# A new order of the attention work on three engines, and two weight subtractions per layer moved to GpSimd

## The edit

The call lists of TensorE, ScalarE and VectorE in the attention stretch of both layers are put in another order; the calls stay the same, apart from two weight subtractions per layer (chunks 18 and 20, of `w_out`), which GpSimd now makes after its last rotation. VectorE waits for GpSimd's count at the place in its list and then raises `lo_ready`.

```diff
@@ -174,6 +174,7 @@
         raw_loaded = [sem(f"raw_loaded{j}") for j in range(RING)]
         hi_ready = sem("hi_ready")
         lo_ready = sem("lo_ready")
+        pool_lo = sem("pool_lo")
         used = sem("used")
         half_ready = sem("half_ready")
         z_rows = [sem(f"z_rows{r}") for r in range(RT)]
@@ -541,6 +542,12 @@
                         rotate(src, [gain_c[:, r, g, :] for g in gains], [gain_s[:, r, g, :] for g in gains], 8,
                                scale=(l * 4 + s + 1, hrs[:, s % 2, r, :].unsqueeze(2).to_broadcast([P, 8, HD])),
                                last=(r == 1))
+                for i in (18, 20):
+                    j = i % RING
+                    eng.wait_ge(hi_ready, l * CHUNKS1 + i + 1)
+                    eng.tensor_tensor(wlo[j][:, :], raw[j][:, :], whi[j][:, :].bitcast(F32), ALU.subtract)\
+                       .then_inc(pool_lo, 1)
+
 
             eng.wait_ge(gain_free, 4)
             pool(eng.memset(index[:, 0:48], 0.0))
@@ -952,21 +959,22 @@
                 three.act = hT
                 first_product(t0, l * 3)
                 row_product(1, 0, 0); row_product(1, 0, 1); row_product(1, 1, 0); row_product(1, 1, 1)
-                row_product(2, 0, 0); row_product(2, 0, 1); row_product(2, 1, 0); row_product(2, 1, 1)
-                row_product(3, 0, 0); turn_heads(0, 0); row_product(3, 0, 1); turn_heads(1, 0); turn_heads(0, 1)
-                row_product(3, 1, 0); index_scores(l, 0); index_scores(l, 1); index_scores(l, 2)
-                index_scores(l, 3); row_product(3, 1, 1); turn_heads(2, 0); index_scores(l, 4); turn_heads(2, 1)
-                index_scores(l, 5); row_product(4, 0, 0); group_scores(0); row_product(4, 0, 1)
-                row_product(4, 1, 0); row_product(4, 1, 1); row_product(5, 0, 0); row_product(5, 0, 1)
-                turn_heads(3, 0); row_product(5, 1, 0); row_product(5, 1, 1); turn_heads(3, 1); group_turn(0)
-                turn_heads(4, 0); turn_heads(4, 1); row_product(6, 0, 0); group_scores(1); group_values(0)
-                row_product(6, 0, 1); row_product(6, 1, 0); row_product(6, 1, 1); group_turn(1)
-                turn_heads(5, 0); turn_heads(5, 1); group_values(1); group_scores(2); row_product(7, 0, 0)
-                row_product(7, 0, 1); row_product(7, 1, 0); group_turn(2); row_product(7, 1, 1); group_scores(3)
-                mix_turn(0, 0); mix_turn(0, 1); group_values(2); out_product(0, 0, 0); out_product(0, 0, 1)
-                group_turn(3); group_values(3); out_product(1, 0, 0); out_product(1, 0, 1); mix_turn(1, 0)
-                mix_turn(1, 1); out_product(0, 1, 0); out_product(0, 1, 1); out_product(1, 1, 0)
-                turn_part(l * 3 + 2, 0, 0); turn_part(l * 3 + 2, 0, 1); out_product(1, 1, 1)
+                row_product(2, 0, 0); row_product(2, 0, 1); turn_heads(0, 0); turn_heads(0, 1)
+                row_product(2, 1, 0); turn_heads(1, 0); row_product(2, 1, 1); index_scores(l, 0)
+                index_scores(l, 1); row_product(3, 0, 0); row_product(3, 0, 1); row_product(3, 1, 0)
+                row_product(3, 1, 1); row_product(4, 0, 0); index_scores(l, 2); index_scores(l, 3)
+                index_scores(l, 4); turn_heads(2, 0); index_scores(l, 5); turn_heads(2, 1); row_product(4, 0, 1)
+                group_scores(0); row_product(4, 1, 0); row_product(4, 1, 1); row_product(5, 0, 0)
+                row_product(5, 0, 1); row_product(5, 1, 0); turn_heads(3, 0); group_turn(0); turn_heads(3, 1)
+                row_product(5, 1, 1); group_values(0); turn_heads(4, 0); turn_heads(4, 1); row_product(6, 0, 0)
+                group_scores(1); row_product(6, 0, 1); row_product(6, 1, 0); row_product(6, 1, 1)
+                row_product(7, 0, 0); group_turn(1); turn_heads(5, 0); turn_heads(5, 1); row_product(7, 0, 1)
+                group_scores(2); row_product(7, 1, 0); row_product(7, 1, 1); group_values(1); group_turn(2)
+                group_scores(3); group_values(2); mix_turn(0, 0); mix_turn(0, 1); group_turn(3)
+                out_product(0, 0, 0); group_values(3); out_product(0, 0, 1); out_product(1, 0, 0)
+                mix_turn(1, 0); mix_turn(1, 1); out_product(1, 0, 1); out_product(0, 1, 0); out_product(0, 1, 1)
+                out_product(1, 1, 0); turn_part(l * 3 + 2, 0, 0); turn_part(l * 3 + 2, 0, 1)
+                out_product(1, 1, 1)
                 three.act = hT
                 eng.wait_ge(turned_lo, l * 12 + 10)
                 ffn(t0, FFN1, l, l * 3 + 2, lambda r: eng.wait_ge(out_added, l * 4 + 3 + r), l * 3 + 3)
@@ -1392,25 +1400,24 @@
                 if l == 0:
                     norm_stats()
                 eng.wait_ge(rs_ready, 2 * l + 1)
-                hi(1, 0); copy_z(l, 0, 0); hi(1, 1); copy_z(l, 0, 1); hi(2, 0); lambda_exp(l); copy_z(l, 1, 0)
-                hi(2, 1); copy_z(l, 1, 1); hi(3, 0); hi(3, 1); copy_z(l, 2, 0); square_heads(l, 0, 0)
-                copy_z(l, 2, 1); square_heads(l, 0, 1); scale_heads(l, 0); hi(4, 0); heads_copy(l, 0, 0)
-                hi(4, 1); heads_copy(l, 1, 0); heads_copy(l, 0, 1); copy_z(l, 3, 0); index_relu(l, 0)
-                index_relu(l, 1); index_relu(l, 2); index_relu(l, 3); square_heads(l, 1, 0); copy_z(l, 3, 1)
-                square_heads(l, 1, 1); heads_copy(l, 2, 0); index_relu(l, 4); index_relu(l, 5)
-                scale_heads(l, 1); heads_copy(l, 2, 1); hi(5, 0); hi(5, 1); copy_z(l, 4, 0)
-                square_heads(l, 2, 0); copy_z(l, 4, 1); square_heads(l, 2, 1); scale_heads(l, 2)
-                attend_exp(A + 0, 0, (0,)); heads_copy(l, 3, 0); hi(6, 0); hi(6, 1); copy_z(l, 5, 0)
-                attend_exp(A + 0, 0, (1, 2)); square_heads(l, 3, 0); heads_copy(l, 3, 1); copy_z(l, 5, 1)
-                square_heads(l, 3, 1); attend_copy(A + 0, 0); attend_copy(A + 0, 1); heads_copy(l, 4, 0)
-                heads_copy(l, 4, 1); scale_heads(l, 3); attend_exp(A + 1, 1); hi(7, 0); copy_z(l, 6, 0)
-                hi(7, 1); copy_z(l, 6, 1); blend_copy(A + 1); heads_copy(l, 5, 0); heads_copy(l, 5, 1)
-                split_hi(t0, 17); diff_stats(l, 1); attend_exp(A + 2, 0, in_bank=False); split_hi(t0, 18)
-                attend_copy(A + 2, 0); attend_copy(A + 2, 1); copy_z(l, 7, 0); copy_z(l, 7, 1)
-                turned_hi_copy(l * 3 + 1, mixT, halves=(0,)); attend_exp(A + 3, 1); split_hi(t0, 19)
-                blend_copy(A + 3); split_hi(t0, 20); diff_stats(l, 3)
-                turned_hi_copy(l * 3 + 1, mixT, halves=(1,)); split_hi(t0, FFN1)
-                turned_hi_copy(l * 3 + 2, hT, halves=(0,)); split_hi(t0, FFN1 + 1)
+                hi(1, 0); hi(1, 1); copy_z(l, 0, 0); copy_z(l, 0, 1); hi(2, 0); lambda_exp(l); hi(2, 1)
+                copy_z(l, 1, 0); copy_z(l, 1, 1); hi(3, 0); hi(3, 1); heads_copy(l, 0, 0); heads_copy(l, 0, 1)
+                copy_z(l, 2, 0); square_heads(l, 0, 0); heads_copy(l, 1, 0); hi(4, 0); index_relu(l, 0)
+                index_relu(l, 1); copy_z(l, 2, 1); square_heads(l, 0, 1); hi(4, 1); scale_heads(l, 0)
+                copy_z(l, 3, 0); square_heads(l, 1, 0); hi(5, 0); copy_z(l, 3, 1); square_heads(l, 1, 1)
+                index_relu(l, 2); index_relu(l, 3); index_relu(l, 4); heads_copy(l, 2, 0); index_relu(l, 5)
+                heads_copy(l, 2, 1); hi(5, 1); scale_heads(l, 1); copy_z(l, 4, 0); square_heads(l, 2, 0)
+                hi(6, 0); copy_z(l, 4, 1); square_heads(l, 2, 1); attend_exp(A + 0, 0, (0, 1)); hi(6, 1)
+                scale_heads(l, 2); attend_exp(A + 0, 0, (2,)); heads_copy(l, 3, 0); copy_z(l, 5, 0)
+                attend_copy(A + 0, 0); square_heads(l, 3, 0); attend_copy(A + 0, 1); heads_copy(l, 3, 1)
+                hi(7, 0); copy_z(l, 5, 1); square_heads(l, 3, 1); heads_copy(l, 4, 0); heads_copy(l, 4, 1)
+                scale_heads(l, 3); attend_exp(A + 1, 1); copy_z(l, 6, 0); copy_z(l, 6, 1); hi(7, 1)
+                split_hi(t0, 17); heads_copy(l, 5, 0); blend_copy(A + 1); heads_copy(l, 5, 1); split_hi(t0, 18)
+                attend_exp(A + 2, 0, in_bank=False); copy_z(l, 7, 0); split_hi(t0, 19); attend_copy(A + 2, 0)
+                attend_copy(A + 2, 1); diff_stats(l, 1); copy_z(l, 7, 1); attend_exp(A + 3, 1)
+                turned_hi_copy(l * 3 + 1, mixT, halves=(0,)); blend_copy(A + 3); diff_stats(l, 3)
+                split_hi(t0, 20); turned_hi_copy(l * 3 + 1, mixT, halves=(1,)); split_hi(t0, FFN1)
+                split_hi(t0, FFN1 + 1); turned_hi_copy(l * 3 + 2, hT, halves=(0,))
                 turned_hi_copy(l * 3 + 2, hT, halves=(1,))
                 ffn(t0, FFN1, l, 2 * l + 1, norm_stats, True)
                 turned_hi_copy(l * 3 + 3, hT, halves=(0,))
@@ -1677,6 +1684,11 @@
                 eng.tensor_tensor(wlo[j][:, 0:n], raw[j][:, 0:n], whi[j][:, 0:n].bitcast(F32),
                                   ALU.subtract).then_inc(lo_ready, 1)
 
+            def lo_from_pool(n):
+
+                eng.wait_ge(pool_lo, n)
+                eng.sem_inc(lo_ready, 1)
+
             def gain_rows(r, h, g=gain):
 
```

(28 more changed lines are left out.)

## The program it belongs to

```python
h = rms_norm(x, attn_norm_g[l])
proj = h @ w_in[l]                      # (mq, mk, mv, dq, dk, dv, sq, sk, sv, iq, ik, iw) by columns
moba = moba_attention(qk(mq, MOBA_HEADS, qg[0]), qk(mk, MOBA_HEADS, kg[0]),
                      split_heads(mv, MOBA_HEADS))
lam = jnp.exp(jnp.sum(lp[0] * lp[1])) - jnp.exp(jnp.sum(lp[2] * lp[3])) + lam_init
diff = diff_attention(dq_h[:, 0::2], dq_h[:, 1::2], dk_h[:, 0::2], dk_h[:, 1::2],
                      split_heads(dv, DIFF_HEADS), lam)
diff = rms_norm(diff, diff_subln_g[l]) * (1.0 - lam_init)
dsa = dsa_attention(qk(sq, DSA_HEADS, qg[2]), qk(sk, DSA_HEADS, kg[2]),
                    split_heads(sv, DSA_HEADS), iq_h, ik_r, iw * (IDX_HEADS ** -0.5))   # top-k by index scores
mix = jnp.concatenate([merge_heads(moba), merge_heads(diff), merge_heads(dsa)], axis=-1)
x = x + mix @ w_out[l]
h2 = rms_norm(x, ffn_norm_g[l])
x = x + (jax.nn.silu(h2 @ w_gate[l]) * (h2 @ w_up[l])) @ w_down[l]
```

## Where the time went without the edit

| | |
|---|---|
| median of 3 executions | 1287.0 us (1286.71 to 1289.38) |
| the profiled execution's own time, its span | 1289.38 us, 1287.6 us |
| TensorE busy | 1257.5 us (98%) |
| VectorE busy | 824.6 us (64%) |
| ScalarE busy | 662.9 us (51%) |
| GpSimd busy | 167.5 us (13%) |
| VectorE's weight subtractions (L1677), all chunks | 201, mean 2242 ns |

### Its profile

The page is one execution under the profiler, slowest core; times in us unless marked ns, Lnnn a source line. Parts: engine busy times, 40 slices in busy tenths (PEclk is TensorE's granted clock), DMA queues, the critical chain, the costliest instruction groups (busy, mean ns, idle before and its releaser), DMA issues.

```text
span 1287.6 us, 16907 instructions
## 1 busy us (share of the span) xinstructions
PE 1257.5 (98%) x6430; PEld 1059.6 (82%) x6430; DVE 824.6 (64%) x987; ACT 662.9 (51%) x981; POOL 167.5 (13%) x158
## 2 busy tenths in 40 slices
PE   8999999999999999999999999999999999999998
PEld 6779788888887988888888899788997777888886
DVE  5898655554679976455457655865695677655444
ACT  5667454444464855434445644645546645634443
POOL 5882000001186500000000000000000003000000
PEclk9999999999998999999999997999999999999999
DMA  7524255556461444555564562333334455455551
GB/s 259 188 71 180 101 216 180 190 195 208 134 227 45 152 152 152 215 180 192 191 212 154 218 213 88 135 130 117 108 122 167 145 188 214 168 185 192 195 200 45
DMA packets 34219, 213.12 MB, mean 166 GB/s; under 512 B 4305, under 2 KB 5585, under 8 KB 11506
## 3 DMA queue, kind: packets, MB, share of 16 engines
q1 hardware_dynamic: 34098, 212.21, 46.8%
q0 software_dynamic: 64, 0.13, 0.0%
HBM read 211.28 MB, written 1.05 MB: 165 GB/s over the span
## 4 chain that ended last, share of the span: by engine, by line
PE 83%; DVE 7%; issue 4%; ACT 3%; POOL 2%; POOLq 0%; DVEq 0%; ACTq 0%
PE bank L580 23%; PE bank L582 23%; PE bank L581 22%; PE bank L994 3%; PE bank L687 3%; DVE wlo L1677 2%; PE bank L746 2%; ACT whi L1220 1%; PE bank L834 1%; PE bank L608 1%; PE bank L706 1%; DVE z L2153 1%; PE bank L1104 1%; ACT probs L1297 1%; PE bank L671 1%
## 5 line engine op out<-in xcount | busy, mean ns | idle before, releaser
L1677 DVE TENSOR_TENSOR wlo<-raw,whi 128x2048 fp32r<-128x2048 f32 (+5 forms) x201 | 449.3, 2242 | 246.8 <-ACT whi L1220 245.5
L1220 ACT ACTIVATE whi<-raw 128x2048 fp32r<-128x2048 f32 (+5 forms) x201 | 369.1, 1843 | 126.6 <-PE bank L582 120.2
L580 PE MATMUL bank<-whi,hT_hi 128*128 128x512 f32 (+4 forms) x1040 | 408.0, 392 | 5.5 <-DVE hT_lo L1707 2.2
L582 PE MATMUL bank<-whi,hT_lo 128*128 128x512 f32 (+4 forms) x1040 | 399.4, 384 | 0.0
L581 PE MATMUL bank<-wlo,hT_hi 128*128 128x512 f32 (+4 forms) x1040 | 398.8, 383 | 0.0
L580 PEld LDWEIGHTS bank<-whi,hT_hi 128*128 128x128 f32 x1040 | 197.3, 190 | 46.1 <-issue 7.2
L582 PEld LDWEIGHTS bank<-whi,hT_lo 128*128 128x128 f32 x1040 | 196.9, 189 | 36.5
L581 PEld LDWEIGHTS bank<-wlo,hT_hi 128*128 128x128 f32 x1040 | 197.4, 190 | 33.3
L580 PE MATMUL bank<-whi,mixT_hi 128*128 128x512 f32 (+1 forms) x248 | 95.2, 384 | 5.8 <-DVE mixT_lo L1707 3.7
L580 PE MATMUL bank<-whi,ffT_hi 128*128 128x512 f32 x240 | 93.7, 390 | 0.0
L582 PE MATMUL bank<-whi,ffT_lo 128*128 128x512 f32 x240 | 93.5, 390 | 0.0
(11 more groups left out here) (283 smaller groups left out, 1446.2 us busy)
## 6 DMA issues: line engine op xcount, KB each, us to landing
raw<-in_ff_loop SPq DMA_DIRECT2D x90, 1024.0 KB, 4.8
raw<-in_w_groups SPq DMA_DIRECT2D x64, 1024.0 KB, 4.8
raw<-in_w_out SPq DMA_DIRECT2D x8, 1024.0 KB, 5.2
raw<-in_ff_first SPq DMA_DIRECT2D x6, 1024.0 KB, 4.8
raw<-in_w_values SPq DMA_DIRECT2D x8, 728.0 KB, 4.1
raw<-in_w_comp SPq DMA_DIRECT2D x4, 1024.0 KB, 6.9
raw<-in_ff_last SPq DMA_DIRECT2D x3, 1024.0 KB, 6.9
raw<-in_w_values SPq DMA_DIRECT2D x4, 736.0 KB, 7.0
```

What stands on the lines that cost most here:

```text
L580: eng.matmul(out, lhsT=hi, rhs=wh, start=start, stop=False)
L582: return eng.matmul(out, lhsT=lo, rhs=wh, start=False, stop=stop)
L1220: eng.activation(whi[j][:, 0:n], raw[j][:, 0:n], ACT.Copy).then_inc(hi_ready, 1)
L1677: eng.tensor_tensor(wlo[j][:, 0:n], raw[j][:, 0:n], whi[j][:, 0:n].bitcast(F32), ALU.subtract).then_inc(lo_ready, 1)
```

## A guess before measuring

The prediction took TensorE to bound the attention stretches, with 8.05 us idle. From 1287.0 us it took 5 us of removed waits and added 3 us of new ones: 1285.0 us, range 1279 to 1294.

## On the chip

Change in run time: +1.0%.

The changed kernel takes 1300.15 us (median of 4, 1299.77 to 1301.81) against 1286.86 us before: 13.3 us slower, ratio 1.0102 with a 95% interval of 1.0085 to 1.0119. The profiled execution has a span of 1300.2 us. The time lies above the predicted range.

A forecast was written before the change was run, and what follows sets the result against it.

The forecast's parts named there:

- TensorE is the limit: Both attention stretches: TensorE busy 125.36 and 126.59 of 130 us, so reordering can win at most 8.05 us, 0.6%.
- About 5 of the 8 us of old waits will go: Attention stretches: row or output products placed between producers and consumers remove about 5 us of TensorE's single waits.
- New waiting of 1 to 3 us a layer at the last group's scores and turn: Scores 3 and turn 3: closer producers and consumers add 1 to 3 us per layer, estimated 3 us over both.
- GpSimd's subtraction costs 5.2 us: Two moved subtractions per layer: four 128x512 passes of 1.30 us on GpSimd; chunk 20's weights needed about 12 us later.
- The case for double: GpSimd's moved subtractions: double the 5.2 us where a pass takes 2.62 us beside a busy VectorE.
- relieved VectorE as expected: Moved subtractions: each frees about 2.2 us of VectorE.
- The strongest way to a slower time: VectorE late before value product 0 and turn 3: 6 us a layer against 4 saved, 1291 us; slower chance 0.30.

## Looking back

### Why the prediction was wrong

**Main cause.** The new order made TensorE wait at two places in each layer, and behind these waits it ran for 7 and 10 us at half clock. The kernel took 1300.15 us in place of 1286.86. At the head, the scale of the first head set came out at 55.7 us in place of 47.5, since VectorE's sum for it had been put behind the index sums and ScalarE's scale behind a rounding that waits for a buffer. GpSimd's rotation stood 7.47 us for the scale, and TensorE 3.1 us for the rotation. With these two calls moved forward again (the early scale) the kernel took 1292.76 us: 7.4 us of 13.3 came back. In the tail, two output products, 5.5 us of matmuls, no longer stood ahead of the turn of the last attention group (turn 3), and the chain from that group's scores over mask, exponential and blend lay open. With the old order of the tail as well, 10.2 us came back (1289.91 us). The rest was GpSimd's subtractions, which stood in VectorE's way in the old tail (a small product took 2.71 us beside one of them in place of 0.15, and VectorE waited 4.69 us for the other): with them back on VectorE too, the kernel took 1285.04 us, ratio 0.9984 to the kernel before.

Point by point:

- *TensorE is the limit, and its 8.05 us of idle time is the most that can be won.* By the medians no run won more than 1.3 us. But this took the clock for constant and counted busy time at half clock as work. The kernel before already showed otherwise: its mean granted clock in layer 1's attention stretch was 0.97, and behind that lay a fall to 0.50 for about 7 us after a 1.9 us wait.
- *About 5 of the 8 us of old waits will go.* The 1.9 us wait ahead of the first scores and the waits of 0.7 and 1.1 us in the tail did go. But the idle time of the same two stretches, 25 to 155 and 345 to 475 us, rose from 8.05 to 14.4 us.
- *New waiting of 1 to 3 us a layer at the last group's scores and turn, 3 us over both layers.* The places were right and the term was mis-sized. The prediction's own figures, a blend 7.2 us behind the scores and under 4 us of matmuls between, already gave over 3 us in each layer; no row stood behind the smaller 3 us for both. With the scale early and the tail's new order kept, TensorE waited 1.1 us ahead of these scores, 0.9 us ahead of the value product behind them and 2.6 us ahead of the turn: 4.6 us a layer.
- *Nothing was said of the head.* That is the step that failed most. The prediction looked for places where producer and consumer came closer in TensorE's list, not in ScalarE's and VectorE's, where the scale moved behind a rounding that waits. Undoing this alone brought back 7.4 us, more than putting the old tail back alone (1.9 us; by the end of layer 1 in the traces 9.3 against 4.3 us).
- *A wait costs its own length* (taken for granted, not said). Here it cost more. With extra matmuls in the waits of head and tail, and all waits for data kept, the granted clock stayed at 1.00 in the attention stretches of the trace and the median fell to 1293.89 us: 6.3 us of the loss was the clock. In that trace 4.8 of the 8.2 us that layer 0 had lost were gone. What remained with the clock up, 3.4 us in layer 0, is put down to the waits by argument, not by a run.
- *GpSimd's subtraction costs 5.2 us, or double beside a busy VectorE, and chunk 20 just fits.* The size was near: 4.6 us, and no wait of TensorE was for it in the changed kernel. The case for double was misread: the GpSimd pass of 1.30 us at 33.64 us, taken as the undisturbed one, also ran beside a VectorE subtraction (33.95 us), and it was VectorE's that took longer, 3.13 us against a mean of 2.24. The move also relieved VectorE as expected: without it the changed kernel took 1308.04 us, 7.9 us more. The sign turns with the order, since in the old tail the same move cost 4.9 us.
- *The strongest way to a slower time: VectorE ends late ahead of the first value product and the last turn, 6 us a layer against 4 saved, 1291 us.* For the last turn the mechanism was right; the first value product shows no wait. The range ended at 1294 us since neither the head nor the clock was in it.

What stays open: the share of the old tail by itself. Timed it gave 1.9 us alone and 2.9 us on top of the early scale, while its trace gave 4.3 us by the end of layer 1; the half-clock stretch in the second block, which no edit touches, varied by as much. The same stretch hides most of what extra matmuls in the head alone gave: 0.9 us by the median, 4.0 us by the end of layer 1. Nor were the two moved calls of the early scale tried apart. The trace suggests that both were needed: the late sum ended at 54.15 us and ScalarE's rounding at 55.26, each well past 47.5.

### What to carry to other kernels

When call lists are reordered, follow each small result (a sum, a scale, a mask) from its producer to the engine that stands still without it, in every engine's list: one put behind an operation that waits for a buffer delays everything behind it. Price a TensorE wait of 1 to 3 us in a dense stretch with the half clock that may follow it, here 7 to 10 us. Before a fall of the clock is charged, look at whether another chain ends later: between the last scores and the last turn 9.6 us passed at half clock and at full clock alike, since the blend was not ready. And compare where the same piece of work starts in two traces, not only the whole times: a stretch that no edit touched varied here by 4 us.

### What the runs showed of the hardware

- Half clock (a granted clock of 0.50) followed TensorE waits shorter than itself: a single wait of 1.85 us in the kernel before (layer 1) was followed by about 7 us of it, and the wait of 3.1 us was followed by half clock all eight times that it stands in a trace, from within the wait or at most 2 us behind it.
- The length of the wait alone does not decide it. With the subtractions back on VectorE, a wait of 1.94 us at 38 to 40 us was followed by a clock of 1.00 up to 69 us. With extra matmuls in the head, a wait of 0.72 us was followed by half clock in layer 1 (at 431 us) and not in layer 0 (at 96 us). The waits of 1.1 and 0.9 us ahead of the last scores and the value product behind them were followed by it in the changed kernel; with the scale early the clock held until a third wait, of 2.6 us.
- Matmuls whose results are thrown away, put into the waits, kept the clock up: 1.00 in place of 0.76 from 62 to 76 us and in place of 0.74 from 124 to 144 us.
- A 128x4 product on VectorE with both inputs in SBUF took 2.71 us in place of 0.15 when it came 2.1 us after the start of a GpSimd subtraction, and ended within 0.02 us of that subtraction's end. The Trainium skill, "SBUF — State Buffer", section "Who interferes with whom", states that a VectorE instruction with two SBUF inputs contends with a GpSimd instruction that reads SBUF, for a pair of ports under an exclusive lock; the trace agrees, 2.71 us in place of 0.15. VectorE's mask additions, with one input in a bank, took 0.69 us beside GpSimd's subtraction in the changed kernel, as they did alone.
